# Differential attention: K turned by VectorE in 32x32 blocks instead of by TensorE

## The chip, the cores and the metric

The kernel runs on 1 core of one Trainium2 chip. The metric is the time of one execution on the device, in microseconds (us). Engines are called PE (TensorE), DVE (VectorE), ACT (ScalarE), POOL (GpSimd) and SP (SyncE).

## The reference, cut to what matters

The program is a stack of three blocks on 256 tokens of width 1024: two blocks of feed-forward, attention, feed-forward, and a third with two kinds of attention and a convolved feed-forward. The change touches one stage, the differential attention of the first block. Everything is float32.

```python
def _diff_attention(h, w_in, w_out, lam_vecs, subln_g, layer_idx):
    b, s, _ = h.shape                      # 1, 256
    nh, dh = DIFF_HEADS, DIFF_HEAD_DIM     # 8, 64
    q, k, v = jnp.split(h @ w_in, 3, axis=-1)          # w_in: 1024 x 3072
    q = q.reshape(b, s, nh, 2, dh)
    k = k.reshape(b, s, nh, 2, dh)
    v = v.reshape(b, s, nh, 2 * dh)
    # rotary embedding on the first 16 of each 64 columns of q and k
    ...
    def block(qb):
        sc = jnp.einsum('bqhcd,bshcd->bhcqs', qb, k).astype(jnp.float32) * scale
        p = jax.nn.softmax(sc, axis=-1)
        a = (p[:, :, 0] - lam * p[:, :, 1]).astype(v.dtype)
        return jnp.einsum('bhqs,bshe->bqhe', a, v)
    o = _from_blocks(lax.map(block, _to_blocks(q)))
    o = _rmsnorm(o, subln_g) * (1.0 - lam_init)
    return o.reshape(b, s, nh * 2 * dh) @ w_out
```

## The kernel before, in words

All weights are streamed through a ring of six slots. A *unit* is 256 rows by 512 columns of a weight (128 partitions x 2 x 512). Each unit is split into a rounded part, cast by ACT (`hi`, line 289), and a rest, subtracted by DVE (`lo`, line 298), and PE multiplies in three passes (`mm3`, lines 306 to 308: 12 matmuls for a unit). The cast of unit n needs unit n-6 to be used up; the subtraction needs the cast; PE needs the subtraction. Each engine has its own instruction stream, written out by hand, and waits on semaphores in the order in which the code issues them.

The projection to Q, K and V has six chunks of 512 columns with four units each: chunks 0 and 1 are Q, 2 and 3 are K, 4 and 5 are V. `chunk_pe` multiplies the units of a chunk into two PSUM banks; `evac_act` (L887) and `evac_dve` (L894) move the two token tiles to `qkv`. Chunks 0, 2, 4 use the banks `Z` and `Z+1` (chunk 0 uses `Y`), chunks 3 and 5 `Z+2` and `Z+3`. The scores of attention are written to banks `Z` and `Z+1` too, so the first scores wait until chunk 4 has been moved out by both engines (`attn_pe` waits for counts of 5 on `s_qa` and `s_qv`).

Units are named here by their number in the stage, 0 to 23: chunk 4 is units 16 to 19, chunk 5 is units 20 to 23. ACT's and DVE's code prepares units six ahead of the chunk: in the place of chunk 4 stand the casts and subtractions of units 22 to 25 (24 and above belong to the next weight), then the evacuation of chunk 4.

Scores need Q and K with the head dimension on partitions. Q is already handled in blocks: when chunks 0 and 1 are out, DVE rotates Q (`rope_dve`, L1388 to L1391) and turns it with four instructions that transpose every 32x32 block (`q_turn0_dve`, L1198), and POOL moves the turned blocks to their places in 32 copies of 32 partitions x 256 (`q_move0_pool`, L1207). K is turned by PE: `qk_turn` (L969) makes 16 transposes of 128x128 into four PSUM banks after chunk 4, and `kT_act` (L990) and `kT_dve` (L998) copy the two halves of each bank, scaled, to `kT1` and `kT` with four instructions each. Then PE multiplies unit 20, then `attn_pe` begins. (`kT` and `kT1` are each half zero, since the two softmaxes of a head share one 128-row operand.)

`attn_pe` runs 16 tasks (8 heads x 2 query tiles) in a software pipeline: at step i PE makes scores i (L1033), does what `between(i)` holds, turns the probabilities of task i-2 (L1049) and multiplies those of task i-3 with V (L1065). DVE takes the row maximum (L1161), ACT the exponentials (L1116), DVE combines the two softmaxes (L1167 to L1170). `between(1)` is unit 21, `between(3, 5, 7, 9)` are halves of units 22 and 23. DVE subtracts unit 26 just ahead of the first maximum.

## Time and profile before

| | |
|---|---|
| time, median of 3 runs | 1353.74 us (1353.26 to 1353.77) |
| the profiled execution | 1353.73 us |
| its span (first to last instruction) | 1351.9 us |
| PE busy | 1341.6 us, 99% |
| DVE busy | 1055.0 us, 78% |
| ACT busy | 779.5 us, 58% |
| POOL busy | 235.3 us, 17% |
| the projection and attention of the first block | from about 194 to 291 us of the span |

The 1.8 us between the span and the execution's time lie before the first instruction and after the last. The profile's page gives shares over the whole span; what one stage does is read from the timelines of its engines, and there each row has the start in us from the span's start, the length, the line in the kernel, what is written and read, and in brackets the idle time ahead of it with what ended it. A row with xN merges N like instructions that stand one behind the other.

### The profile page before, as it was taken

What the parts mean: (1) busy time and instruction counts of PE and PEld (TensorE: products, weight loads), DVE (VectorE), ACT (ScalarE), POOL (GpSimd) and SP (SyncE); (2) the same over time, 40 slices, a digit from 0 to 9 for tenths busy, and PEclk for the clock granted to TensorE, in tenths of its full rate; (3) what the DMA queues carried; (4) which work ended last, traced back from release to release, by engine and by line L of the source; (5) the groups of instructions that cost most, each with busy time, mean ns of one, the idle gap of its engine ahead of it and who ended that gap; (6) DMA issues with size and microseconds to landing.
All of it is one profiled execution on the core that took longest, in us unless ns stands there. A gap on an engine that the chain in (4) does not pass through costs nothing.

```text
span 1351.9 us, 20912 instructions
## 1 busy us (share of the span) xinstructions
PE 1341.6 (99%) x6297; PEld 1120.3 (83%) x6297; DVE 1055.0 (78%) x1886; ACT 779.5 (58%) x1394; POOL 235.3 (17%) x403
## 2 busy tenths in 40 slices
PE   8999999999999999999999999999999999999999
PEld 7888888878888888888888888888888998888887
DVE  6888877877888878888776878888768876688885
ACT  7444465677444465444566864444555675588884
POOL 2322214211111000000017100000013200033331
PEclk9999999999999999999999999999999999999999
DMA  9976747425656647556656446666675623565561
GB/s 299 255 212 204 229 131 250 137 63 176 209 189 192 212 133 234 192 186 196 208 187 203 125 147 215 197 196 193 202 220 148 196 92 109 181 193 186 186 195 68
DMA packets 193434, 248.45 MB, mean 184 GB/s; under 512 B 17242, under 2 KB 135270, under 8 KB 193251
## 3 DMA queue, kind: packets, MB, share of 16 engines
q1 hardware_dynamic: 189856, 242.38, 56.5%
q0 software_dynamic: 3408, 5.33, 1.6%
q8 instruction: 30, 0.49, 0.2%
q14 instruction: 25, 0.20, 0.0%
q10 hardware_dynamic: 115, 0.05, 0.0%
HBM read 244.40 MB, written 1.18 MB: 182 GB/s over the span
## 4 chain that ended last, share of the span: by engine, by line
PE 96%; DVE 1%; ACT 1%; issue 1%; DMA 0%; SPq 0%; ACTq 0%; DVEq 0%
PE ps L306 26%; PE ps L307 26%; PE ps L308 26%; PE ps L343 2%; PE ps L333 2%; PE ps L336 2%; PE ps L1033 2%; PE ps L435 1%; PE ps L433 1%; PE ps L434 1%; PE ps L1065 1%; PE ps L358 1%; PE ps L1049 1%; PE ps L969 1%; PE ps L388 1%
## 5 line engine op out<-in xcount | busy, mean ns | idle before, releaser
L298 DVE TENSOR_TENSOR wlo<-raw,whi 128x1024 fp32r<-128x1024 f32 (+2 forms) x454 | 547.3, 1228 | 139.7 <-ACT whi L289 137.3
L289 ACT CAST whi<-raw 128x1024 fp32r<-128x1024 f32 (+2 forms) x453 | 463.7, 1043 | 270.4 <-PE ps L308 261.1
L306 PE MATMUL ps<-whi,xhi 128*128 128x512 f32 (+1 forms) x1200 | 467.5, 390 | 0.0
L308 PE MATMUL ps<-whi,xlo 128*128 128x512 f32 (+1 forms) x1200 | 463.9, 387 | 0.0
L307 PE MATMUL ps<-wlo,xhi 128*128 128x512 f32 (+1 forms) x1200 | 463.7, 386 | 0.0
L308 PEld LDWEIGHTS ps<-whi,xlo 128*128 128x128 f32 x1200 | 225.3, 188 | 44.0
L306 PEld LDWEIGHTS ps<-whi,xhi 128*128 128x128 f32 x1200 | 225.4, 188 | 42.9
L307 PEld LDWEIGHTS ps<-wlo,xhi 128*128 128x128 f32 x1200 | 225.4, 188 | 42.8
L803 DVE STREAM_TRANSPOSE qkv<-qkv 32x128 f32<-32x128 f32 x576 | 174.3, 303 | 8.0
L306 PE MATMUL ps<-whi,thi 128*128 128x512 f32 x384 | 149.6, 390 | 0.0
L308 PE MATMUL ps<-whi,tlo 128*128 128x512 f32 x384 | 149.4, 389 | 0.0
L307 PE MATMUL ps<-wlo,thi 128*128 128x512 f32 x384 | 149.4, 389 | 0.0
L612 POOL TENSOR_SCALAR ry<-ssy 128x1 f32<-128x1 f32 x12 | 3.6, 302 | 489.5 <-ACT sqa L597 489.5
L756 ACT CAST thi<-qkv 128x256 fp32r<-128x256 f32 x72 | 25.7, 404 | 103.8 <-DVE qkv L803 103.8
L306 PEld LDWEIGHTS ps<-whi,thi 128*128 128x128 f32 x384 | 72.1, 188 | 15.4 <-ACT qkv L1428 0.5
L308 PEld LDWEIGHTS ps<-whi,tlo 128*128 128x128 f32 x384 | 72.1, 188 | 15.0
L307 PEld LDWEIGHTS ps<-wlo,thi 128*128 128x128 f32 x384 | 72.1, 188 | 14.8
L1500 POOL COPY qkv<-qkv 32x128 f32<-32x128 f32 x144 | 59.5, 413 | 95.2 <-DVE qkv L1543 89.6
L747 ACT ACTIVATE qkv<-ps,rx 128x256 f32<-128x256 f32 x88 | 37.0, 472 | 67.7 <-PE ps L308 66.4
L787 DVE SCALAR_TENSOR_TENSOR qkv<-ps,rx,qkv 128x256 f32<-128x256 f32 x88 | 38.5, 480 | 38.4 <-ACT qkv L747 38.4
L1647 POOL DMA_DIRECT2D aux<-rpb_scratch x64 | 35.3, 559 | 77.6 <-DVE qkv L803 73.3
L343 PE MATMUL ps<-whi,xlo 128*128 128x512 f32 x128 | 38.5, 402 | 0.0
(238 smaller groups left out, 1356.5 us busy)
## 6 DMA issues: line engine op xcount, KB each, us to landing
raw<-in_ffn_wg_dram SPq DMA_DIRECT2D x176, 256.0 KB, 3.3
raw<-in_ffn_wu_dram SPq DMA_DIRECT2D x176, 256.0 KB, 4.0
raw<-in_ffn_wd_dram SPq DMA_DIRECT2D x176, 256.0 KB, 2.9
raw<-in_w_ffn_up_dram SPq DMA_DIRECT2D x88, 256.0 KB, 3.6
raw<-in_diff_w_in_dram SPq DMA_DIRECT2D x48, 256.0 KB, 3.6
raw<-in_na_w_in_dram SPq DMA_DIRECT2D x48, 256.0 KB, 3.3
raw<-in_w_in_dram SPq DMA_DIRECT2D x48, 256.0 KB, 3.5
raw<-in_w_ffn_down_dram SPq DMA_DIRECT2D x44, 256.0 KB, 3.4
```

Of the source, the lines that this page charges most:

```text
L289: nc.scalar.copy(whi[:, s, :, 0:w], raw[:, s, :, 0:w]).then_inc(s_hi, 1)
L298: nc.vector.tensor_tensor(wlo[:, s, :, 0:w], raw[:, s, :, 0:w], whi[:, s, :, 0:w].bitcast(F32), ALU.subtract).then_inc(s_lo, 1)
L306: nc.tensor.matmul(o, ahi[:, c], whi[:, s, i, b], start=start, stop=False)
L307: nc.tensor.matmul(o, ahi[:, c], wlo[:, s, i, b], start=False, stop=False)
L308: last = nc.tensor.matmul(o, alo[:, c], whi[:, s, i, b], start=False, stop=stop)
L333: nc.tensor.matmul(o, xhi[:, 2 * j + i, c], whi[:, s, i], start=j == 0 and i == 0, stop=False)
L343: last = nc.tensor.matmul(o, xlo[:, 2 * j + i, c], whi[:, s, i], start=False, stop=j == UP - 1 and i == 1)
L747: nc.scalar.activation(silu[:, t], ps[:, base + t, 0:FC], ACT.Silu, scale=rx[:, t:t + 1]).then_inc(s_si, 1)
L787: nc.vector.scalar_tensor_tensor(out=hs[:, t], in0=ps[:, base + t, FC:2 * FC], scalar=rx[:, t:t + 1], in1=silu[:, t], op0=ALU.mult, op1=AL ...
L803: ins = nc.vector.transpose(hT[32 * q:32 * q + 32].rearrange("p j (t c) -> p j t c", t=NT)[:, :, :, 32 * i:32 * i + 32], hs[32 * i:32 * i ...
L1500: ins = nc.gpsimd.tensor_copy(up_to(0, q, i), up_blocks(0, q, i))
L1647: pool.dma_start(nab[cc::16, :, w], src).then_inc(s_nab, 16)
```

## The change

K of the differential attention is no longer turned by PE. DVE transposes K in 32x32 blocks, in place in `qkv`, with four instructions of 128x512 right after K's rotation, ahead of the subtractions of units 22 to 25 and of the evacuation of chunk 4 (`k_turn0_dve`). The turned blocks are moved, scaled, to `kT` and `kT1` in 32 instructions of 32 partitions x 256: 6 by POOL behind its 32 copies of Q, 14 by ACT between the casts of units 23 and 24, 12 by DVE right behind the transposes. `kT_act` and `kT_dve` are no longer called in this stage (the four plus four copies from PSUM). PE multiplies units 20 and 21 ahead of the first scores; `between(1)` is empty. The other lines of the diff only count a shared semaphore anew, since the first stage no longer adds to it.

```diff
         def attn_pe(pe, m, kind, between):
...
-                if i % 4 == 0:
-                    pe.wait_ge(s_ktv, 4 * m + p // 2 + 1)
-                    pe.wait_ge(s_kta, 4 * m + p // 2 + 1)
+                if kind == "diff" and i == 0:
+                    pe.wait_ge(s_kmp, 1)
+                    pe.wait_ge(s_kma, 1)
+                    pe.wait_ge(s_kmv, 1)
+                if kind == "b2" and i % 4 == 0:
+                    pe.wait_ge(s_ktv, 4 + p // 2 + 1)
+                    pe.wait_ge(s_kta, 4 + p // 2 + 1)
...
+        def k_turn0_dve(dve):
+            dve.wait_ge(s_qr, 2)
+            for t in range(NT):
+                for c0 in (D, D + 512):
+                    k = qkv[:, t, c0:c0 + 512]
+                    nc.vector.transpose(k, k).then_inc(s_kb0, 1)
+
+        def k_block(t, i, q):
+            to, cols = (kT, kT1)[q // 2], slice(t * P + 32 * i, t * P + 32 * (i + 1))
+            return (to[32 * q:32 * q + 32, :, cols],
+                    qkv[32 * i:32 * i + 32, t, D:2 * D].rearrange("p (a b c) -> p a b c", a=8, c=32)[:, :, q])
+
+        def k_move0(eng, quadrants, move, done):
+            eng.wait_ge(s_kz, 2)
+            for t in range(NT):
+                eng.wait_ge(s_kb0, 2 * t + 2)
+                for i, q in quadrants:
+                    ins = move(*k_block(t, i, q))
+            ins.then_inc(done, 1)
+
+        def k_move0_pool(pool):
+            k_move0(pool, [(i, 0) for i in range(3)],
+                    lambda o, k: nc.gpsimd.tensor_scalar(o, k, HD ** -0.5, None, ALU.mult), s_kmp)
+
+        def k_move0_act(act):
+            k_move0(act, [(3, 0), (0, 2), (1, 2)] + [(i, 1) for i in range(4)],
+                    lambda o, k: nc.scalar.activation(o, k, ACT.Copy, scale=HD ** -0.5), s_kma)
+
+        def k_move0_dve(dve):
+            k_move0(dve, [(2, 2), (3, 2)] + [(i, 3) for i in range(4)],
+                    lambda o, k: nc.vector.tensor_scalar(o, k, HD ** -0.5, None, ALU.mult), s_kmv)
...
             q_move0_pool(pool)
+            k_move0_pool(pool)
...
             def qkv_act(m, n0, r):
-                for e in range(5):
+                for e in range(4):
                     tops_act(act, n0 + UP * e)
                     evac_act(act, m, n0, e, r, IN_ORDER)
-                kT_act(act, m)
+                tops_act(act, n0 + UP * 4, range(2))
+                k_move0_act(act)
+                tops_act(act, n0 + UP * 4, range(2, UP))
+                evac_act(act, m, n0, 4, r, IN_ORDER)
                 tops_act(act, n0 + UP * 5, range(1))
...
                         if e == 1:
                             q_turn0_dve(dve)
+                        else:
+                            k_turn0_dve(dve)
+                            k_move0_dve(dve)
                 tops_dve(dve, n0 + UP * 4)
                 evac_dve(dve, m, n0, 4, r, IN_ORDER)
-                kT_dve(dve, m)
                 tops_dve(dve, n0 + UP * 5, range(1))
...
-                pe.wait_ge(s_qr, 2)
                 pe.wait_ge(s_cst2, 16)
-                pe.wait_ge(s_qa, 6 * m + 4)
-                pe.wait_ge(s_qv, 6 * m + 4)
-                qk_turn(pe, m, kind, 1)
-                chunk_pe(pe, m, n0, 5, range(1))
+                chunk_pe(pe, m, n0, 5, range(2))
                 pe.wait_ge(s_qm0, 1)
...
                 def between(i):
-                    if i == 1:
-                        chunk_pe(pe, m, n0, 5, range(1, 2))
```

On DVE, between the end of K's rotation (L1391) and the first row maxima (L1161), stood before:

```order
L1391 TENSOR_TENSOR qkv<-sqa 128x16x16 [waits dve_step]
L298 TENSOR_TENSOR wlo<-raw,whi 128x1024 [waits hi_done] x4
L894 TENSOR_SCALAR qkv<-ps,rx 128x512 [waits unit_used]
L998 TENSOR_SCALAR kT<-ps 64x512 [waits qk_transposed] x4
L298 TENSOR_TENSOR wlo<-raw,whi 128x1024 [waits hi_done]
L1161 TENSOR_REDUCE nmx<-ps 128x2 [waits scores_done] x2
```

The same place now (lines of the changed kernel: L1431 is the rotation, L1211 the transposes, L1238 the moves, L302 the subtraction, L898 the evacuation, L1166 the maximum):

```order
L1431 TENSOR_TENSOR qkv<-sqa 128x16x16 [waits dve_step]
L1211 STREAM_TRANSPOSE qkv<-qkv 128x512 [waits qkv_ready]
L1211 STREAM_TRANSPOSE qkv<-qkv 128x512 x3
L1238 TENSOR_SCALAR qo<-qkv 32x8x32 [waits first_key_blocks_transposed,kT_rest_zero]
L1238 TENSOR_SCALAR qo<-qkv 32x8x32 x5
L1238 TENSOR_SCALAR qo<-qkv 32x8x32 [waits first_key_blocks_transposed]
L1238 TENSOR_SCALAR qo<-qkv 32x8x32 x5
L302 TENSOR_TENSOR wlo<-raw,whi 128x1024 [waits hi_done] x4
L898 TENSOR_SCALAR qkv<-ps,rx 128x512 [waits unit_used]
L302 TENSOR_TENSOR wlo<-raw,whi 128x1024 [waits hi_done]
L1166 TENSOR_REDUCE nmx<-ps 128x2 [waits scores_done] x2
```

Sixteen instructions came in ahead of the four subtractions and the evacuation of chunk 4, and the four copies behind that evacuation went out.

On PE, from the end of chunk 4 to the third scores, stood before (L306 to L308 are one weight unit's matmuls, L1033 is scores; rows that repeat a unit's three lines are left out):

```order
L969 MATMUL ps<-cst,qkv 128x128 [waits chunk_evac_act,chunk_evac_dve,consts_landed,qkv_ready]
L969 MATMUL ps<-cst,qkv 128x128 x15
L306 MATMUL ps<-whi,xhi 128x512 [waits lo_done,chunk_evac_dve,chunk_evac_act]
...
L1033 MATMUL ps<-kT,qo 128x256 [waits chunk_evac_dve,kT_ready,chunk_evac_act,kT1_ready,kT_rest_zero,first_queries_moved]
L1033 MATMUL ps<-qo 128x256
L1033 MATMUL ps<-kT,qo 128x256
L1033 MATMUL ps<-qo 128x256
L306 MATMUL ps<-whi,xhi 128x512 [waits lo_done,chunk_evac_dve,chunk_evac_act]
...
L1033 MATMUL ps<-kT,qo 128x256 [waits exp_done]
```

What stands there now, behind the matmuls of units 20 and 21 (L1038 is scores, L1054 the turn of the probabilities):

```order
L1038 MATMUL ps<-kT,qo 128x256 [waits first_keys_moved_by_pool,chunk_evac_dve,first_keys_moved_by_act,chunk_evac_act,first_keys_moved_by_dve,kT_rest_zero,first_queries_moved]
L1038 MATMUL ps<-qo 128x256
L1038 MATMUL ps<-kT,qo 128x256
L1038 MATMUL ps<-qo 128x256
L1038 MATMUL ps<-kT,qo 128x256 [waits exp_done]
L1038 MATMUL ps<-qo 128x256
L1054 MATMUL ps<-cst,ex 128x128 [waits probs_ready]
```

The transposes are gone, unit 21 moved from between scores 1 and scores 2 to ahead of scores 0, and from scores 0 to the first turn nothing stands between the steps of attention.

## Rows read from the trace of the kernel before

**Rows 1.** The page: PE's share, the clock by 40 slices, the chain's engines.
```profile
PE 1341.6 (99%) x6297; PEld 1120.3 (83%) x6297; DVE 1055.0 (78%) x1886; ACT 779.5 (58%) x1394; POOL 235.3 (17%) x403
...
PEclk9999999999999999999999999999999999999999
...
PE 96%; DVE 1%; ACT 1%; issue 1%; DMA 0%; SPq 0%; ACTq 0%; DVEq 0%
```

**Rows 2.** Timeline of PE, 247 to 258 us: start, length, what, idle before.
```profile
247.38 1.91 PE L969 MATMUL ps<-cst,qkv 128*128 128x128 f32 x16
249.04 0.48 PE L306 MATMUL ps<-whi,xhi 128*128 128x512 f32 x1
...
251.86 0.59 PE L1033 MATMUL ps<-kT,qo 128*128 128x256 f32 x2
...
253.40 0.58 PE L306 MATMUL ps<-whi,xhi 128*128 128x512 f32 x1
...
256.33 0.59 PE L1033 MATMUL ps<-kT,qo 128*128 128x256 f32 x2
...
257.25 0.41 PE L1049 MATMUL ps<-cst,ex 128*128 128x128 f32 x2
```

**Rows 3.** Timeline of DVE, 239 to 257 us.
```profile
239.83 0.64 DVE L1388 TENSOR_TENSOR sqa<-qkv,cst 128x256 f32<-128x256 f32 x1
...
243.74 3.89 DVE L298 TENSOR_TENSOR wlo<-raw,whi 128x1024 fp32r<-128x1024 f32 x3
...
249.85 0.75 DVE L894 TENSOR_SCALAR qkv<-ps,rx 128x512 f32<-128x512 f32 x1
250.52 2.46 DVE L998 TENSOR_SCALAR kT<-ps 64x512 f32<-64x512 f32 x4
...
254.34 1.28 DVE L1161 TENSOR_REDUCE nmx<-ps 128x2 f32<-128x512 f32 x2
256.11 0.16 DVE L1167 RECIPROCAL wgt<-rs 128x1 f32<-128x1 f32 x1 [0.49 <-ACT ex L1116]
...
256.62 0.48 DVE L1170 SCALAR_TENSOR_TENSOR ex<-ex,wgt 128x256 f32<-128x256 f32 x1
```

**Rows 4.** Timeline of ACT, 244 to 256 us.
```profile
244.91 1.05 ACT L289 CAST whi<-raw 128x1024 fp32r<-128x1024 f32 x1 [1.67 <-PE ps L308]
...
249.29 2.05 ACT L990 ACTIVATE qo<-ps 64x512 f32<-64x512 f32 x4
...
255.05 0.47 ACT L1116 ACTIVATE ex<-ps,nmx 128x256 f32<-128x256 f32 x1 [1.89 <-DVE nmx L1161]
```

**Rows 5.** Timeline of DVE, 204 to 222 us, before POOL moves Q.
```profile
204.94 4.63 DVE L298 TENSOR_TENSOR wlo<-raw,whi 128x1024 fp32r<-128x1024 f32 x4 [0.47 <-ACT whi L289]
...
218.06 0.42 DVE L1388 TENSOR_TENSOR sqa<-qkv,cst 128x256 f32<-128x256 f32 x1
...
221.21 2.49 DVE L1198 STREAM_TRANSPOSE aux<-qkv 128x512 f32<-128x512 f32 x4
```

**Rows 6.** Groups by line and form, whole span: count | busy us, mean ns.
```profile
L1435 ACT COPY qkv<-qkv 32x128 f32<-32x128 f32 x108 | 32.0, 296 | 1.4
...
L803 DVE STREAM_TRANSPOSE qkv<-qkv 32x128 f32<-32x128 f32 x576 | 174.3, 303 | 8.0
...
L1868 DVE CAST whi<-raw 128x1024 fp32r<-128x1024 f32 x1 | 0.7, 694 | 6.3 <-DMA raw<-in_ffn_wu_dram 6.3
...
L2024 DVE TENSOR_SCALAR aux<-ps 32x256 f32<-32x256 f32 x1 | 0.4, 416 | 0.0
```

**Rows 7.** POOL's 32 copies of Q (L1207): ns min/median/max, first and last start.
```profile
L1207 POOL COPY qo<-aux x32: 387/398/1407, 222.7 to 244.1; 32x256 f32<-32x256 f32 x32
```

**Rows 8.** Timeline of PE at the program's start.
```profile
2.67 2.50 PE L490 MATMUL ps<-cst 128*128 128x128 f32 x10 [2.67 <-DMA cst<-in_const_pack_dram]
...
5.30 1.11 PE L358 MATMUL ps<-cst,h 128*128 128x128 f32 x4
...
7.17 0.66 PE L358 MATMUL ps<-cst,h 128*128 128x128 f32 x4
```

More of the change, by code:

```diff
@@ L218, in build @@
         s_qm0 = sem("first_queries_moved")
+        s_kb0 = sem("first_key_blocks_transposed")
+        s_kmp = sem("first_keys_moved_by_pool")
+        s_kma = sem("first_keys_moved_by_act")
+        s_kmv = sem("first_keys_moved_by_dve")
         s_qb = sem("query_blocks_transposed")
@@ L973, in qT_act @@
             for bk in range(4):
-                act.wait_ge(s_qt, 8 + bk + 1)
+                act.wait_ge(s_qt, 4 + bk + 1)
                 if m == 2 and bk >= 2:
@@ L988, in kT_act @@
             for bk in range(4):
-                act.wait_ge(s_qt, 6 * m + bk + 1)
+                act.wait_ge(s_qt, 8 + bk + 1)
                 nc.scalar.activation(kT1[HD:P, 2 * bk:2 * bk + 2, :].rearrange("p k c -> p (k c)"), ps[HD:P, Y + bk],
-                                     ACT.Copy, scale=HD ** -0.5 if m == 0 else 1.0).then_inc(s_kta, 1)
+                                     ACT.Copy, scale=1.0).then_inc(s_kta, 1)
         def kT_dve(dve, m):
             for bk in range(4):
-                dve.wait_ge(s_qt, 6 * m + bk + 1)
+                dve.wait_ge(s_qt, 8 + bk + 1)
                 o, i = kT[0:HD, 2 * bk:2 * bk + 2, :].rearrange("p k c -> p (k c)"), ps[0:HD, Y + bk]
-                if m == 0:
-                    nc.vector.tensor_scalar(o, i, HD ** -0.5, None, ALU.mult).then_inc(s_ktv, 1)
-                else:
-                    nc.vector.tensor_copy(o, i).then_inc(s_ktv, 1)
+                nc.vector.tensor_copy(o, i).then_inc(s_ktv, 1)
         def pv_bank(half, t):
@@ L1037, in turn @@
                 p, t = TASKS[i]
-                if i == 0:
-                    pe.wait_ge(s_ktv, 4 * (m + 1))
-                    pe.wait_ge(s_kta, 4 * (m + 1))
+                if i == 0 and kind == "b2":
+                    pe.wait_ge(s_ktv, 8)
+                    pe.wait_ge(s_kta, 8)
                 if kind == "diff":
@@ L1231, in na_k_act @@
             for bk in range(4):
-                act.wait_ge(s_qt, 4 + bk + 1)
+                act.wait_ge(s_qt, bk + 1)
                 nc.scalar.activation(*by_column(slice(HD, P), bk), ACT.Copy, scale=HD ** -0.5).then_inc(s_kta, 1)
@@ L1236, in na_k_dve @@
             for bk in range(4):
-                dve.wait_ge(s_qt, 4 + bk + 1)
+                dve.wait_ge(s_qt, bk + 1)
                 nc.vector.tensor_scalar(*by_column(slice(0, HD), bk), HD ** -0.5, None, ALU.mult).then_inc(s_ktv, 1)
@@ L1264, in scores @@
                 if i % 4 == 0:
-                    pe.wait_ge(s_ktv, 4 + p // 2 + 1)
-                    pe.wait_ge(s_kta, 4 + p // 2 + 1)
+                    pe.wait_ge(s_ktv, p // 2 + 1)
+                    pe.wait_ge(s_kta, p // 2 + 1)
                 for q in range(2):
@@ L1274, in turn @@
                 if i == 0:
-                    pe.wait_ge(s_ktv, 8)
-                    pe.wait_ge(s_kta, 8)
+                    pe.wait_ge(s_ktv, 4)
+                    pe.wait_ge(s_kta, 4)
                 pe.wait_ge(s_a, b + i + 1)
@@ L2135, in na_qkv_pe @@
                 pe.wait_ge(s_qtd, 1)
-                pe.wait_ge(s_kta, 4 + 3)
-                pe.wait_ge(s_ktv, 4 + 3)
+                pe.wait_ge(s_kta, 3)
+                pe.wait_ge(s_ktv, 3)
                 chunk_pe(pe, 1, n0, 5, range(1))
```

## The prediction

> **What bounds the kernel now.** I read the page first, then the timelines of PE, DVE and ACT around the end of the K projection, then the groups of instructions for prices. The page shows PE busy for 99% of the span at an undiminished clock, and the chain that ended last is 96% PE [rows 1]. So time can only be won by taking work from PE, and is lost wherever PE is made to wait.
>
> In PE's timeline the 16 transposes of K start at 247.38 and unit 20 at 249.04: they cost 1.66 us. Unit 20 takes until 251.86 (2.82 us), scores 0 and 1 until 253.40, unit 21 until 256.33 (2.93 us), scores 2 follow, and the first turn of probabilities starts at 257.25. None of these rows has an idle time in front [rows 2]. At that first turn I compare the two kernels: by then both have done the same matmuls, but for the transposes, and behind it PE's instructions are the same. A shift of this point is a shift of the end.
>
> What to see in DVE's timeline: K's rotation ends and the next instruction starts at 243.74; the evacuation of chunk 4 runs from 249.85 to 250.60, 1.3 us ahead of the scores that wait for it. The maximum of scores 0 starts at 254.34, ACT's exponential at 255.05, DVE's reciprocal at 256.11, and the combined probabilities are out at 256.62 + 0.48 = 257.10 [rows 3, 4]. These 2.76 us from maximum to probabilities are a chain of latencies, and PE did not notice them because unit 21 stood beside them.
>
> **The change part by part.**
>
> *PE.* The transposes go (-1.66). Units 20 and 21 follow chunk 4 at once, so PE is ready for scores 0 at 247.38 + 2 x 2.82 = 253.0. The cover of the first softmax is spent by then.
>
> *DVE's transposes.* The four have the form of those of Q, which took 2.49 us [rows 5]. From 243.8 they end at 246.3. In place instead of into another tile is not shown; I allow 2.4 to 3.0.
>
> *DVE's twelve moves.* No row has a 32x256 operation from SBUF to SBUF with one source. From PSUM one took 0.416 us; a subtraction of 1024 elements takes 1.13 from one to the next (4.63 for four); but the one cast of 1024 elements with a single SBUF source took only 0.694 [rows 5, 6]. With (1.23 - 0.416) / 768 = 1.06 ns an element, where 1.23 is 4.63 less three steps of 1.13, the fixed part is 0.145; the cast then comes to (0.694 - 0.145) / 1024 = 0.54 ns an element. A move is 0.145 + 256 x 0.54 ns = 0.28. Instructions on 32 partitions do not overlap: 576 small transposes were busy for 174.3 us at 303 ns each, the full sum [rows 6]. So 0.30 each, 3.6 for twelve. Ends: 0.20 if they do overlap (2.4 in all), 0.43 at the PSUM row's price (5.2). I take 3.6, since the cast is the row nearest in source.
>
> The Trainium skill, "VectorE: DVE Perf Modes", says in "The perf-mode tier table" that a float32 tensor_scalar in SBUF runs at twice the rate, and in "Two Vector instructions with no wait between them" that an instruction whose input or output starts in another group of 32 partitions than the last one's is held until the earlier ones finish. By these rules the twelve cost the 3.6 taken; without the first 5.2, without the second 2.4. The cast and the small transposes agree.
>
> *POOL beside DVE.* The rotation of Q, without POOL, took from 218.06 to 221.21 (3.15); the same eight instructions for K, with POOL copying, took from 239.83 to 243.74 (3.91), 0.1 each more. The first instruction went from 0.42 to 0.64 [rows 3, 5]. POOL's own copies went from 0.39 up to 1.41 [rows 7]. POOL will be at its six K moves beside the first four or so of DVE's: 0.4. Ends 0 and 1.2. DVE is then through with the moves at 246.3 + 3.6 + 0.4 = 250.3.
>
> *What is queued behind the moves.* Four subtractions and the evacuation of chunk 4, on which the first scores wait: 4 x 1.13 + 0.75 = 5.3 [rows 3, 5]. The evacuation ends at 255.6, not at 250.60. Scores 0 start at about 255.7; PE, ready at 253.0, stands for 2.7 us. The four copies from PSUM that go (2.46) came behind the evacuation, so their removal frees nothing ahead of it.
>
> *ACT.* Fourteen moves: copies of 32x128 took 0.296 each without overlap [rows 6], and a cast of 1024 takes 1.05 [rows 4], so (1.05 - 0.296) / 896 = 0.84 ns an element and 0.40 for 256. Fourteen take 5.7. They start when half the transposes are done, at 245.2, and end at 250.9. Casts 24 and 25 follow to 253.0, the evacuation of its half to 253.8, cast 26 to 254.9. DVE's fourth subtraction wants cast 25 at 253.7: met by 0.7. At 0.30 a move ACT ends 1.4 earlier, at 0.50 1.4 later, and then DVE waits 0.7 for it.
>
> *POOL.* Its last copy of Q starts at 244.1 and is no longer in the way of subtractions. Six moves at 0.4 beside the transposes and after end by 248; at 1.41 each, from 245.2, they end at 253.7 [rows 7]. Both ends are ahead of 255.6, so POOL decides nothing.
>
> *From the evacuation to the first turn.* Subtraction 26 is still ahead of the maximum: from 255.55 with 1.13 it lets the maximum start at 256.7. The chain of 2.76 follows, now uncovered: probabilities at 259.45, the first turn at 259.6. Scores 2 fit beside it: exponential 0 is out at 256.7 + 1.77 = 258.5 (254.34 to 256.11 in rows 3), and they take 0.9.
>
> *The loads* of units 28 on are issued 6.6 us later, since they wait for the subtractions of units 22 on. Their slots are multiplied in steps 3 to 9 of attention, behind the point of comparison, so nothing wants them sooner.
>
> **The sum.** 259.6 - 257.25 = 2.35 us later. Read from PE: it waits 2.7 for the evacuation, 1.3 ahead of scores 2 (scores 1 are through at 255.7 + 1.54 = 257.2, exponential 0 at 258.5) and 0.2 ahead of the turn, 4.2 in all, against 1.66 won and some 0.1 of changeovers. On the execution's own 1353.73 that is 1356.1; the median of the runs shown is 1353.74, so nothing is to be converted. A change of 0.2% is 2.7 us, about what a measurement tells from none.
>
> **The rivals.**
>
> *The moves at the dear end.* At 0.43 each, all else as above, the first turn comes 1.6 later: 1357.7. For it: the only row with exactly this shape. Against: its source was PSUM, and the cast shows the faster rate for SBUF.
>
> *The clock falls.* PE would do 2.4 us of scores in the 6.6 us from 253.0 to 259.6. Before, the granted clock stayed at its upper level, 2.4 GHz, in every slice [rows 1]; but at the program's start, after 2.67 us without work, four transposes took 1.11 us where four alike took 0.66 from 7.17 on, which is the lower level, 1.2 GHz, in their pace [rows 8]. If PE works again 4.5 us at half pace (2.67 to 7.17), 2.2 are lost on top: 1358.3. Decisive is whether the two waits, of 2.7 and 1.3 us with scores between, count as rest.
>
> The Trainium skill, "TensorE: Matmul & The Clock Gate", Part 1, has it that the array falls back to half its clock after an idle stretch and needs sustained work to come back. Whether interrupted idleness like this one suffices no run here shows; by that rule taken strictly the forecast would become this rival.
>
> *All at the cheap end.* Moves of 0.20 on DVE and 0.30 on ACT, no disturbance: DVE is through at 248.7 and evacuates to 254.0, 1.6 earlier than forecast, so the turn is at 258.0: 1354.5. For it: big instructions do overlap by 0.1.
>
> *The evacuation is in time.* Then PE's 1.66 is won. Scores 0 at 253.0, maximum at 253.8, turn at 253.8 + 2.76 = 256.6, 0.65 earlier: 1353.1, the other side, and too little to be told. It decides from where DVE is through with its moves by 247.6 (253.0 less 5.3): 1.3 us for twelve, 0.11 each, under every row. Even with that, since the softmax lost its cover, the change cannot reach 0.2%.
>
> **How the numbers follow.** The forecast, with its own range of 1355.2 to 1357.1, has 0.54, of which 0.18 lie above 1356.4; the dear end 0.13; the clock 0.14; the cheap end 0.13; the evacuation in time 0.04; 0.02 is left for a gain that I do not see. Slower by over 0.2%: 0.18 + 0.13 + 0.14 = 0.45. Within: 0.36 + 0.13 + 0.04 = 0.53. Faster: 0.02. The range goes from inside the cheap end, 1353.8, to above the clock's case, 1359.0.
>
> **What would show it.** In the changed profile: no PE transposes after chunk 4; four DVE transposes of 2.5 us in all from 243.8; twelve moves to about 250; the evacuation ending near 255.6, and in front of scores 0 an idle time of PE of 2 to 3 us put down to DVE; a second one of 1 to 1.5 us ahead of scores 2, put down to ACT's exponential; the first turn near 259.6; from there every row shifted alike. The clock rival would show in scores of twice their length. The prediction is wrong if scores 0 start before 254, or if idle times later in attention shrink by more than 0.5 us in total.

## The result, and the profile after

The changed kernel takes 1359.43 us (median of 6 runs, 1358.83 to 1360.47), the kernel before 1353.76 beside it (6 runs, 1353.26 to 1354.07). The ratio is 1.0041, with a 95% interval of 1.0031 to 1.0050: slower by 5.7 us. The forecast was 1356.1, and 1359.43 lies just above the top of its range. The profiled execution took 1359.7 us with a span of 1357.9, 6.0 more than before, so its trace stands well for the loss. One execution of the experiments below, 1681.16 us at a mean granted clock of 0.753 in the second round of 36 extra matmuls, is left out of its kernel's median.

The page of the changed kernel, against [rows 1]: busy times of the engines, the granted clock in 40 slices, and the chain that ended last by engine.

```profile
PE 1342.9 (99%) x6281; PEld 1120.5 (83%) x6281; DVE 1059.1 (78%) x1898; ACT 782.7 (58%) x1404; POOL 239.6 (18%) x409
...
PEclk9999999899999999999999999999999999999999
...
PE 94%; ACT 2%; DVE 2%; issue 1%; DMA 0%; SPq 0%; ACTq 0%; DVEq 0%
```

PE has 16 instructions less and is busy 1.3 us *longer*. One slice of the clock shows 8 where all showed 9. Both point to the eighth slice, 238 to 272 us, where K is turned. The timeline of PE there, against [rows 2]:

```profile
252.81 0.39 PE L312 MATMUL ps<-whi,xlo 128*128 128x512 f32 x1
257.43 1.19 PE L1038 MATMUL ps<-kT,qo 128*128 128x256 f32 x2 [4.24 <-issue]
258.42 1.06 PE L1038 MATMUL ps<-qo 128*128 128x256 f32 x2
259.27 1.06 PE L1038 MATMUL ps<-kT,qo 128*128 128x256 f32 x2
260.13 1.06 PE L1038 MATMUL ps<-qo 128*128 128x256 f32 x2
261.31 1.22 PE L1038 MATMUL ps<-kT,qo 128*128 128x256 f32 x2
262.33 1.06 PE L1038 MATMUL ps<-qo 128*128 128x256 f32 x2
263.18 0.49 PE L1054 MATMUL ps<-cst,ex 128*128 128x128 f32 x2
263.51 0.60 PE L1038 MATMUL ps<-kT,qo 128*128 128x256 f32 x2
```

PE was through with unit 21 at 253.2, where the forecast had it (253.0). Then it stood for 4.24 us, not 2.7. And scores 0 to 2 took about twice their length, 1.19 for a pair where [rows 2] have 0.59; only at 263.51 is a pair back at 0.60. The first turn came at 263.18: 5.93 us later than before, where 2.35 was forecast. The last product with V of this attention starts at 298.93 (292.89 before), 6.0 later. So the whole loss but 0.1 is there by the first turn, and from there on the rows are shifted alike, as the forecast had it.

The windows of PE (columns: stretch, its length, PE busy and instructions, granted clock, share of the DMA engines, GB/s):

```profile
252.00:256.00 4.00, 1.20 (x6) 1.00 0.45 144
256.00:258.00 2.00, 0.57 (x2) 0.64 0.78 238
258.00:260.00 2.00, 2.00 (x6) 0.50 0.89 252
260.00:262.00 2.00, 1.87 (x5) 0.50 0.97 354
262.00:264.00 2.00, 2.00 (x9) 0.65 0.51 180
264.00:266.00 2.00, 2.00 (x12) 1.00 0.00 0
```

The granted clock was at its upper level, 2.4 GHz, when PE began to wait, fell to 0.50 (1.2 GHz) ahead of scores 0, and came back in the window of the first turn.

DVE's timeline, against [rows 3]:

```profile
244.07 2.49 DVE L1211 STREAM_TRANSPOSE qkv<-qkv 128x512 f32<-128x512 f32 x4
246.59 5.11 DVE L1238 TENSOR_SCALAR qo<-qkv 32x256 f32<-32x256 f32 x12
251.73 4.63 DVE L302 TENSOR_TENSOR wlo<-raw,whi 128x1024 fp32r<-128x1024 f32 x4
256.28 0.74 DVE L898 TENSOR_SCALAR qkv<-ps,rx 128x512 f32<-128x512 f32 x1
256.94 1.21 DVE L302 TENSOR_TENSOR wlo<-raw,whi 128x1024 fp32r<-128x1024 f32 x1
259.51 0.69 DVE L1166 TENSOR_REDUCE nmx<-ps 128x2 f32<-128x512 f32 x1 [1.36 <-PE ps L1038]
```

No idle time stands ahead of the evacuation (L898). It ends at 257.02, and scores 0 start 0.41 later: the wait that the timeline puts down to "issue" is for this evacuation. (With unit 21 put back, further down, the timeline names it.) Transposes (2.49) and subtractions (4.63) are as forecast; the moves took 5.11 instead of 3.6 + 0.4. DVE's moves as a line of their own (ns shortest, median, longest, then first and last start):

```profile
L1238 DVE TENSOR_SCALAR qo<-qkv x12: 285/438/457, 246.6 to 251.4; 32x256 f32<-32x256 f32 x12
```

And POOL's:

```profile
L1230 POOL TENSOR_SCALAR kT<-qkv x6: 838/840/883, 245.5 to 250.1; 32x256 f32<-32x256 f32 x6
```

DVE's shortest move, 0.285, is the one priced in the forecast. But POOL's six took 0.84 each where 0.4 was taken, so POOL was busy until 250.9, beside ten of DVE's twelve, and those took 0.44. ACT's fourteen took 5.98 (5.7 forecast), and its half of chunk 4 was out at 254.05, well ahead of DVE.

### The profile page after: what moved, and what is told of

Read it like the earlier page. It is cut to its first block, busy times and chain, and to the rows that moved or that the text cites. A ratio compares the mean times of both kernels' runs of the same rounds, so it can differ in the third digit from the quotient of the medians.

```text
span 1357.9 us, 20905 instructions
## 1 busy us (share of the span) xinstructions
PE 1342.9 (99%) x6281; PEld 1120.5 (83%) x6281; DVE 1059.1 (78%) x1898; ACT 782.7 (58%) x1404; POOL 239.6 (18%) x409
## 4 chain that ended last, share of the span: by engine, by line
PE 94%; ACT 2%; DVE 2%; issue 1%; DMA 0%; SPq 0%; ACTq 0%; DVEq 0%
PE ps L310 26%; PE ps L312 26%; PE ps L311 26%; PE ps L347 2%; PE ps L337 2%; PE ps L340 2%; PE ps L1038 2%; PE ps L439 1%; PE ps L437 1%; PE ps L438 1%; PE ps L1070 1%; PE ps L362 1%; PE ps L1054 1%; ACT whi L293 1%; PE ps L392 1%
## 5 line engine op out<-in xcount | busy, mean ns | idle before, releaser
L302 DVE TENSOR_TENSOR wlo<-raw,whi 128x1024 fp32r<-128x1024 f32 (+2 forms) x454 | 546.4, 1225 | 139.2 <-ACT whi L293 136.8
L312 PE MATMUL ps<-whi,xlo 128*128 128x512 f32 (+1 forms) x1200 | 463.9, 387 | 0.0
L312 PEld LDWEIGHTS ps<-whi,xlo 128*128 128x128 f32 x1200 | 225.3, 188 | 44.0
L312 PE MATMUL ps<-whi,tlo 128*128 128x512 f32 x384 | 149.4, 389 | 0.0
L312 PEld LDWEIGHTS ps<-whi,tlo 128*128 128x128 f32 x384 | 72.1, 188 | 15.1
```

Source lines behind the costliest of these rows:

```text
L302: nc.vector.tensor_tensor(wlo[:, s, :, 0:w], raw[:, s, :, 0:w], whi[:, s, :, 0:w].bitcast(F32), ALU.subtract).then_inc(s_lo, 1)
L312: last = nc.tensor.matmul(o, alo[:, c], whi[:, s, i, b], start=False, stop=stop)
```

## The experiments

"Before" is in each case the kernel before, run on the same chip: medians of 1354.03, 1354.06 and 1354.04 us in the three groups of runs. Experiments are edits of the changed kernel unless said otherwise. "PE's wait" lists PE's idle times of 0.15 us and more between the weight unit ahead of scores 0 and the first turn; "first turn" is the time in the trace at which the first turn of probabilities starts, 257.25 before.

| kernel | median us (range, runs) | ratio to before (95%) | PE's wait | first turn |
|---|---|---|---|---|
| changed, again | 1359.23 (1358.91 to 1359.88, 5) | 1.0039 (1.0026 to 1.0051) | 4.16 | 263.07 |
| 36 extra matmuls (18 calls) | 1358.23 (1357.60 to 1359.16, 7) | 1.0032 (1.0021 to 1.0044) | 0.17 + 0.97 | 261.38 |
| the same, again | 1358.81 (1357.92 to 1359.01, 5) | 1.0034 (1.0021 to 1.0047) | 0.97 | 261.41 |
| 72 extra matmuls (36 calls) | 1361.36 (1361.12 to 1363.14, 5) | 1.0056 (1.0042 to 1.0070) | 0.97 | 266.60 |
| POOL copies | 1357.52 (1356.80 to 1358.88, 7) | 1.0026 (1.0015 to 1.0038) | 3.06 + 0.40 + 0.15 | 261.39 |
| unit 21 back | 1361.51 (1360.60 to 1361.69, 5) | 1.0054 (1.0041 to 1.0067) | 6.89 | 264.88 |
| evacuation first | 1358.86 (1357.80 to 1359.41, 5) | 1.0035 (1.0021 to 1.0049) | 4.96 | 261.67 |
| only unit 21 | 1355.23 (1355.02 to 1355.42, 11) | 1.0009 (1.0000 to 1.0018) | 0.97 | 258.90 |
| spread | 1354.78 (1354.32 to 1355.24, 11) | 1.0005 (0.9996 to 1.0014) | 0.97 | 256.93 |
| spread, other steps | 1355.58 (1355.28 to 1356.24, 11) | 1.0012 (1.0003 to 1.0021) | 0.97 | 256.61 |
| with unit 21 halved | 1354.83 (1354.57 to 1355.49, 11) | 1.0006 (0.9997 to 1.0015) | 0.37 | 256.95 |
| with new shares | 1352.54 (1352.11 to 1353.49, 11) | 0.9989 (0.9980 to 0.9998) | none | 255.48 |

**Is the clock a cause of its own?** Theory: of the 5.93 us, some 1.8 are scores at the lower level. Rival: the scores are long because they meet something else (the DMA engines are 0.9 busy there). The test puts matmuls of a constant into PE's wait, which write to a bank that nobody reads.

```diff
                 chunk_pe(pe, m, n0, 5, range(2))
+                keep_warm(pe, 36, ps[:, Y + 1, 0:P])
```

> The changed kernel, with 36 matmuls of the identity (128x128, as at the program's start) put between unit 21 and scores 0, into a PSUM bank that is free there: 3.9 us of PE work inside the 4.6 us in which PE waits for the evacuation of chunk 4 (252.8 to 257.4). DVE's and ACT's streams stay as they are. Theory (DVE's queue makes PE wait, and the wait costs the clock as well): the granted clock stays at 2.4 GHz, scores take 0.43 an operand again instead of 0.86, the first turn comes at 261.0 instead of 263.2, time 1357.3. Rival (the lower clock lies beside waits for DVE and ACT and costs nothing): the first turn stays at 263, time 1359.4.

The size was wrong: each of the 36 is two matmuls, and 72 took 8.0 us (to 262.7), longer than the wait that they were to fill. Its stage was 1.6 late besides, and the trace shows that the edit has no part in it: PE waited for an input's load at the program's start, which the changed kernel's trace does not have.

```profile
8.17 1.11 PE L362 MATMUL ps<-cst,h 128*128 128x128 f32 x4 [0.98 <-DMA h<-in_x_dram]
```

The next matmuls also ran at half pace for longer (a pair of L392 took 1.05 to 1.20, where the changed kernel's take 0.66 to 0.73). At 182 us, long before the edited place, this kernel is already 1.6 behind the changed one (the same transposes at 183.94 and 182.31). The profiled execution was also the slowest of its five. This one says only that the clock stays up. With 18 in the place of 36:

> The changed kernel, with 18 of the identity's matmuls put between unit 21 and scores 0 (they take 0.22 us each at the upper clock, as 72 halves in 8.0 us showed): 4.0 us, within PE's wait for the evacuation of chunk 4. Theory (the lower clock has a price of its own beside the wait): scores 0 at 257.4 as without them, but at 2.4 GHz; the maximum at 258.2 instead of 259.5 and the first turn at 261.1 instead of 263.2, time 1357.4. Rival (the lower clock lies beside waits for DVE and ACT): the first turn stays at 263, 1359.4.

PE in the kernel with 18 calls (36 matmuls):

```profile
253.06 4.18 PE L494 MATMUL ps<-cst 128*128 128x128 f32 x36
257.40 0.67 PE L1038 MATMUL ps<-kT,qo 128*128 128x256 f32 x2 [0.17 <-issue]
...
260.34 0.70 PE L1038 MATMUL ps<-kT,qo 128*128 128x256 f32 x2 [0.97 <-ACT ex L1121]
...
261.38 0.44 PE L1054 MATMUL ps<-cst,ex 128*128 128x128 f32 x2
```

And its windows, same columns as above:

```profile
256.00:258.00 2.00, 1.83 (x15) 1.00 0.71 225
258.00:260.00 2.00, 1.37 (x7) 1.00 0.77 238
```

Scores 0 start at the same time (257.40, since the evacuation is as late as before), the DMA engines are as busy, but the clock stays at 1.00, a pair of scores takes 0.67, and the turn comes at 261.38 in place of 263.18. So in the profiled executions the rival has fallen. Both kernels were run once more:

> The changed kernel once more, to stand on one chip beside its version with 18 warming matmuls: 1359.4, clock at half from scores 0 to the first turn.

> The changed kernel with 18 warming matmuls once more, on one chip with the changed kernel alone. Theory (the clock has its own price): 1.5 to 2.0 us faster than that, 1357.6. Rival (it lies beside waits): equal within 0.3.

In the profiles the price is 1.80 and 1.66 us. In the timed runs it is less. Side by side in this round the medians are 1359.23 and 1358.81, only 0.42 apart, where 1.5 to 2.0 was expected: by that number alone the rival's 0.3 is nearer. Over all rounds the median of the 11 runs of the changed kernel is 1359.23, that of the 12 with the 36 matmuls 1358.48, 0.75 less, and the ranges overlap. The two traces of the kernel with the 36 matmuls are of two of its faster executions (1357.79 and 1357.92); the others go up to 1359.16 at a granted clock of 0.999 or 1.000, so something other than the clock spreads them. What that is no trace shows. Two of the next kernels, whose clock did not fall alike in each run, give a second, weak reading of the size.

**Is POOL's scaled move the cause of the slow moves on DVE?** Theory: yes, the six at 0.84 keep POOL beside DVE. Rival: the moves are slow by themselves or through ACT. POOL's moves become plain copies (K's blocks there stay unscaled).

```diff
-                    lambda o, k: nc.gpsimd.tensor_scalar(o, k, HD ** -0.5, None, ALU.mult), s_kmp)
+                    lambda o, k: nc.gpsimd.tensor_copy(o, k), s_kmp)
```

> The changed kernel, with POOL's six K moves as copies, which leaves the scaling of these blocks out. Theory (POOL's scaled moves of 0.84 us each disturb DVE's moves, 0.44 beside them and 0.29 alone): POOL is through at 248.1 instead of 250.95, DVE's moves take 0.44 four times and 0.29 eight times, 4.1 us instead of 5.1, the evacuation of chunk 4 ends 1.0 earlier, and the time falls by 1.0 to 1.5, to 1358.2. Rival (DVE's moves are slow by themselves, or by ACT's beside them): they keep 0.44, time 1359.4.

POOL's moves in this kernel, as a line of their own:

```profile
L1230 POOL COPY kT<-qkv x6: 390/390/392, 245.5 to 247.6; 32x256 f32<-32x256 f32 x6
```

And DVE's:

```profile
L1238 DVE TENSOR_SCALAR qo<-qkv x12: 284/290/420, 246.6 to 250.3; 32x256 f32<-32x256 f32 x12
```

POOL is through at 248.0, and DVE's moves are 0.42 only until then; the other eight take 0.29. DVE is through at 250.6 instead of 251.7, the forecast's 250.3 to within 0.3, and scores 0 start 1.2 earlier (256.23). ACT ran its moves throughout both, so it is not ACT. The time is 1.7 us less (1357.52 against 1359.23; 1.0 to 1.5 was expected), since the clock is also back sooner: 1.00 in the window from 260 to 262 us, where the changed kernel has 0.50.

In this kernel the clock did not fall alike in all runs. By their mean granted clocks the seven are 1356.80 and 1356.96 us at 1.000, 1357.33 and 1358.33 at 0.999, 1357.52 and 1357.67 at 0.998, 1358.88 at 0.997. The evacuation-first kernel below has 1357.80 and 1358.18 at 0.999, and 1358.86, 1359.30, 1359.41 at 0.997. So in the same program the runs with the lower mean are slower by 1.1 us (1358.0 at 0.997 to 0.998 against 1356.9 at 1.000) and by 1.2 (1359.2 at 0.997 against 1358.0 at 0.999): between the 0.75 and the 1.8. These are means of two or three runs each, in a kernel family that spreads by 1.6 us at an unfallen clock, and a mean of 0.999 does not tell for sure whether the clock fell here, as one run with the 36 matmuls has it too. The size in timed runs stays open between 0.4 and 1.8.

**What is unit 21 worth ahead of the scores?** It goes back behind scores 1, and all else stays.

```diff
-                chunk_pe(pe, m, n0, 5, range(2))
+                chunk_pe(pe, m, n0, 5, range(1))
...
                 def between(i):
+                    if i == 1:
+                        chunk_pe(pe, m, n0, 5, range(1, 2))
```

> The changed kernel with unit 21 back between scores 1 and 2, all else alike. Theory (with DVE's queue as it is PE has to wait for the evacuation, and a unit that waits behind it is then done at half the clock): PE idle from 250.3 to 257.4, scores 0 and 1 until 260.9, unit 21 until 264.7, first turn at 265.6 instead of 263.2, time 1361.8. Rival (to have unit 21 as cover for the softmax is worth its 2.7 us there too): first turn at 262 or sooner, 1358.

PE's timeline in this kernel:

```profile
257.34 1.19 PE L1038 MATMUL ps<-kT,qo 128*128 128x256 f32 x2 [6.89 <-DVE qkv L898]
...
264.88 0.38 PE L1054 MATMUL ps<-cst,ex 128*128 128x128 f32 x2
```

PE's timeline names what it waits for here: DVE's evacuation, L898, which ends at 257.02. Scores 0 come when they did in the changed kernel, and the wait is longer by unit 21. The turn is 0.7 ahead of what I expected, since the clock is back at 1.00 in the window from 262 us on, where the changed kernel has 0.65. So in the changed kernel that unit costs nothing: the wait would be there without it. Undoing this part alone makes it 2.1 to 2.3 us slower (1361.51 against 1359.43 and, in the same round, 1359.23).

The other half of that question is the part done alone: the kernel before, transposes on PE and all, with unit 21 ahead of the scores.

```diff
                 qk_turn(pe, m, kind, 1)
-                chunk_pe(pe, m, n0, 5, range(1))
+                chunk_pe(pe, m, n0, 5, range(2))
...
-                    if i == 1:
-                        chunk_pe(pe, m, n0, 5, range(1, 2))
```

> The kernel before (K turned by PE), with unit 21 ahead of scores 0 and nothing between scores 1 and 2. Theory (unit 21 covered the first softmax, so its move alone costs): scores 0 at 254.7, maximum at 255.5, probabilities 2.76 later, first turn at 258.3, 1.0 later than before: 1354.9, PE idle about 0.9 ahead of scores 2, clock undiminished. Rival (the move is free, all the cost comes from DVE's moves): first turn within 0.3 of 257.25, 1353.9.

PE's timeline (L1033 and L1049 are scores and turns, as in the kernel before):

```profile
254.92 0.59 PE L1033 MATMUL ps<-kT,qo 128*128 128x256 f32 x2
...
257.79 0.70 PE L1033 MATMUL ps<-kT,qo 128*128 128x256 f32 x2 [0.97 <-ACT ex L1116]
...
258.90 0.30 PE L1049 MATMUL ps<-cst,ex 128*128 128x128 f32 x1
```

Its stage runs 0.34 late already at chunk 4, so the first turn is 1.3 later than before by this alone, and the time 1.2 (1355.23 against 1354.03 to 1354.06). That is the uncovered softmax: 0.97 of waiting ahead of scores 2, and the rest in the rows beside the wait, where matmuls no longer overlap (the first pair of scores 2 takes 0.70 for 0.59). It is within 0.2% of before, with an interval that begins at 1.0000.

**Does the evacuation's place explain the wait?** Both engines move chunk 4 out ahead of the preparation of units 22 to 25 (DVE) and of units 24 and 25 (ACT).

```diff
+                evac_act(act, m, n0, 4, r, IN_ORDER)
                 tops_act(act, n0 + UP * 4, range(2, UP))
-                evac_act(act, m, n0, 4, r, IN_ORDER)
...
+                evac_dve(dve, m, n0, 4, r, IN_ORDER)
                 tops_dve(dve, n0 + UP * 4)
-                evac_dve(dve, m, n0, 4, r, IN_ORDER)
```

> The changed kernel, with both evacuations of chunk 4 right behind the K moves, ahead of the subtractions of units 22 to 25 (and casts 24 and 25), all else alike. Theory (what counts is DVE's whole queue up to the first maximum, since scores 2 hang on it too): scores 0 start at 252.9 without a wait, but the maximum of scores 0 stands behind five subtractions and comes at 258.0, so PE's wait only moves to ahead of scores 2; with the clock at half after it the first turn is at 261, time 1357.5. Rival (the late evacuation alone is the cause): the first turn comes at 256.7 to 257.5, time 1353.3 to 1354.

PE in this kernel:

```profile
252.95 0.59 PE L1038 MATMUL ps<-kT,qo 128*128 128x256 f32 x2
...
259.80 1.22 PE L1038 MATMUL ps<-kT,qo 128*128 128x256 f32 x2 [4.96 <-ACT ex L1121]
...
261.67 0.64 PE L1054 MATMUL ps<-cst,ex 128*128 128x128 f32 x2
```

DVE:

```profile
251.67 0.75 DVE L898 TENSOR_SCALAR qkv<-ps,rx 128x512 f32<-128x512 f32 x1
252.34 5.75 DVE L302 TENSOR_TENSOR wlo<-raw,whi 128x1024 fp32r<-128x1024 f32 x5
258.01 1.28 DVE L1166 TENSOR_REDUCE nmx<-ps 128x2 f32<-128x512 f32 x2
```

Scores 0 start at once, at 252.95. But now five subtractions stand ahead of the first maximum, which starts at 258.01, and PE waits 4.96 for the exponential instead of 4.24 for the evacuation. The clock falls again, and half pace outlasts the first turn: scores 3, at 262.10, still take 1.06 a pair. So the turn comes 0.7 and the time 1.4 us after what was expected. The work on DVE's queue is what PE waits for, and the place of the evacuation only says at which instruction.

**Can the subtractions wait?** Units 22 and 23 are multiplied at steps 3 to 9 of attention, units 24 on behind it. So as well as the evacuation first, DVE keeps only the subtraction of unit 22 there. Those of units 23 to 26 go between the tasks of attention, where those of 27 to 29 already were: seven in all, one each at steps 2, 4 to 8 and 17 (ACT's casts 26 to 29 at steps 3, 4, 6 and 16).

```diff
-                tops_dve(dve, n0 + UP * 4)
                 evac_dve(dve, m, n0, 4, r, IN_ORDER)
-                tops_dve(dve, n0 + UP * 5, range(1))
+                tops_dve(dve, n0 + UP * 4, range(1))
...
+                    if i in (2, 4, 5, 6, 7, 8, 17):
+                        lo(dve, n0 + UP * 4 + RING + (2, 4, 5, 6, 7, 8, 17).index(i) + 1)
```

> The changed kernel, with the evacuations of chunk 4 right behind the K moves, only the subtraction of unit 22 ahead of the first maximum, and the subtractions of units 23 to 28 in steps 2 and 4 to 8 of attention (casts 26 and 27 in steps 3 and 4). Theory (the queue ahead of the first maximum is the cause): scores 0 at 252.9, maximum at 253.9, first turn at 256.9, clock at 2.4 GHz throughout, 0.4 earlier than the kernel before: 1353.3. Rival (the turned blocks themselves, their disturbance or late readiness, cost the time): PE still waits over 2 us ahead of scores 0, time over 1356.

PE's timeline:

```profile
253.04 0.59 PE L1038 MATMUL ps<-kT,qo 128*128 128x256 f32 x2
...
255.90 0.70 PE L1038 MATMUL ps<-kT,qo 128*128 128x256 f32 x2 [0.97 <-ACT ex L1121]
...
266.34 0.44 PE L1054 MATMUL ps<-cst,ex 128*128 128x128 f32 x2 [0.43 <-DVE ex L1175]
...
271.61 0.44 PE L1054 MATMUL ps<-cst,ex 128*128 128x128 f32 x2 [0.61 <-DVE ex L1175]
```

This shows the cause: with DVE's queue out of the way the change costs 4.7 us less (1354.78 against 1359.43), and before and after are the same within the measurement. ACT's cast of unit 26 went too, but it was not what counted: in the evacuation-first kernel ACT had stood idle for 3.83 us ahead of its first exponential, waiting for DVE's maximum. The first turn is at 256.93, 0.3 *ahead* of before. The time is still 1.5 over the 1353.3 expected. The gain is given back in the loop, where the late subtractions make PE wait 0.43 and 0.61 for the combined probabilities; the last product with V starts 1.0 later than before (293.87). I held the places of the subtractions to be at fault and tried steps 2, 3, 5, 7, 9, 13 and 17:

> As the version with the evacuations first and the subtractions spread over attention, but with the subtractions of units 23 to 29 in steps 2, 3, 5, 7, 9, 13 and 17, where PE has weight units of its own in steps 3, 5, 7 and 9. Theory (in that version PE waited 0.43 and 0.61 us at turns because subtractions stood in steps 4, 6 and 8 of DVE's queue): those two waits go, PE's attention ends 1.0 earlier, 1353.7. Rival (the waits come from ACT's casts 26 and 27 in steps 3 and 4): they stay, 1354.8.

Two of PE's rows:

```profile
261.88 0.33 PE L1054 MATMUL ps<-cst,ex 128*128 128x128 f32 x1 [0.89 <-DVE ex L1175]
...
284.14 0.44 PE L1054 MATMUL ps<-cst,ex 128*128 128x128 f32 x2 [0.94 <-DVE ex L1175]
```

The two waits went, but others of 0.89 and 0.94 came in their place, and the time rose by 0.8 where it was to fall by 1. Steps 2 and 13 still held subtractions with no weight unit on PE beside them. That a subtraction of 1.2 us on DVE is too much at such a step is a reading of the two kernels; the last kernel below, which has none there before step 17, bears it out.

**A version that beats both?** Two kernels. The first takes the steps of the last one and halves unit 21, one half ahead of the scores and one behind scores 1 as cover; the scale of K goes into the evacuations of its chunks, so that all moves are plain copies.

```diff
-                chunk_pe(pe, m, n0, 5, range(2))
+                chunk_pe(pe, m, n0, 5, range(1))
+                last_chunk_half(pe, n0 + UP * 5 + 1, 1, 0, Z + 2, Z + 3)
...
+                    if i == 1:
+                        last_chunk_half(pe, n0 + UP * 5 + 1, 1, 1, Z + 2, Z + 3)
```

> As the version before in this list, and: the scaling of K is put into the evacuations of chunks 2 and 3 (by a scaled copy of the norm's factor), so all 32 K moves are plain copies and POOL's take 0.4 us; and unit 21 is split, half ahead of scores 0, half between scores 1 and 2. Theory (disturbance by POOL costs DVE's moves 1.0 to 1.5 us; the chain from the evacuation through the first softmax sets the first turn): DVE is through with its moves at 250.6, evacuation at 251.3, scores 0 at 251.7 without a wait, maximum at 252.5, first turn at 255.5, against 257.25 before: 1352.0 to 1352.4. Rival (something else in the queue, such as ACT's casts, takes the place): first turn at 257 or later, 1354.

1354.83: no better than the spread, and over the 1352.0 to 1352.4 expected. It lost 0.37 ahead of scores 0, to ACT, and kept waits of 0.88, 0.41 and 0.94 in the loop. Its first turn of 256.95 stands for less than it seems: this trace is of one of its two slowest executions and ran 0.7 behind that of the changed kernel from the program's start on (183.00 for 182.31 at the landmark above), so the turn was won and the loop lost it again. The second shares out the sixteen moves of each token tile anew, 4 to DVE, 6 to ACT, 6 to POOL (8, 12 and 12 in all), and puts the subtractions at steps 3, 5, 7 and 9, where halves of units 22 and 23 stand on PE as cover, and three at 17.

```diff
+                    if i in (3, 5, 7, 9):
+                        lo(dve, n0 + UP * 4 + RING + (i - 1) // 2)
+                    if i == 17:
+                        for j in (5, 6, 7):
+                            lo(dve, n0 + UP * 4 + RING + j)
```

> As the version with split unit 21 and K scaled in the evacuations, with the K moves dealt out anew (POOL 12, ACT 12, DVE 8) and the subtractions of units 23 to 26 in steps 3, 5, 7 and 9 of attention, where PE has weight units, those of 27 to 29 behind the last step. Theory (subtractions in steps without weight units held up the turns by 0.9, 0.4 and 0.9 us, and the saving of 1.2 at the first turn was lost there): DVE's moves end at 250.0, evacuations at 250.8 and 251.3, first turn at 255.4, no idle of 0.9 later; 1352.1 to 1352.5. Rival (attention's loop has no room for four subtractions more on DVE wherever they stand): the idle times only move, 1354.5.

PE's timeline in this kernel (L1047 is scores, L312 the half of unit 21, L1063 the turn):

```profile
251.52 0.59 PE L1047 MATMUL ps<-kT,qo 128*128 128x256 f32 x2
...
253.05 0.58 PE L312 MATMUL ps<-whi,xhi 128*128 128x512 f32 x1
...
254.62 0.59 PE L1047 MATMUL ps<-kT,qo 128*128 128x256 f32 x2
255.48 0.38 PE L1063 MATMUL ps<-cst,ex 128*128 128x128 f32 x2
```

DVE's (L1247 is the moves, L904 the evacuation, L1175 the maximum):

```profile
246.44 3.36 DVE L1247 COPY qo<-qkv 32x256 f32<-32x256 f32 x8
249.82 0.75 DVE L904 TENSOR_SCALAR qkv<-ps,rx 128x512 f32<-128x512 f32 x1
...
252.58 0.69 DVE L1175 TENSOR_REDUCE nmx<-ps 128x2 f32<-128x512 f32 x1 [0.87 <-PE ps L1047]
```

The moves still take 0.42 each beside POOL, but there are eight. The evacuation ends at 250.6, as before [rows 3], scores 0 follow with no wait, and the first turn is 1.77 ahead of before, as much as the transposes cost (1.66). Of this the loop keeps 1.4: the last product with V starts at 291.45. PE's idle there is 0.32, 0.41, 0.21, 0.41 and 0.43, against 0.24, 0.16, 0.21, 0.42 and 0.46 before. Which of the three steps (the halves of unit 21, the shares, the places of the subtractions) brings how much was not taken apart. The time is 1352.54, 1.5 us under before (ratio 0.9989, 0.9980 to 0.9998) and 6.7 to 6.9 under the changed kernel (1359.23 and 1359.43).

## Why the prediction was wrong, point by point

The direction and the mechanism were right: DVE's queue makes the evacuation late, and PE, which nothing else can occupy, waits. What failed is the size of two terms: the disturbance of DVE's moves by POOL, taken at 0.4, and the fall of PE's clock, left out of the sum at nothing and put among the rivals. With them the turn came at 263.18 instead of 259.6. The 3.58 us are:

- **DVE's moves, +1.1.** The step "POOL will be at its six K moves beside the first four or so of DVE's: 0.4" had POOL's moves at 0.4 by the price of copies [rows 7]. They are scaled, and take 0.84; so ten of twelve DVE moves were disturbed, at 0.15 each, 1.5 in all. That is over the upper end given (1.2). The sentence "so POOL decides nothing" held for POOL's own end only. The plain-copy kernel shows it: 4.0 instead of 5.1. The undisturbed price was right (0.28 calculated, 0.285 to 0.290 measured), and so was one behind the other: twelve took 5.11 in all at a median of 0.438. The dear end, 0.43 each, came about, but for another reason than the rival had.
- **The clock, +1.8 in the profile.** This is the rival with a chance of 0.14. It was decided by whether waits of 2.7 and 1.3 us with scores between would count as rest. They were 4.24 and 0.13, and the clock fell. In the timed runs the term lies between 0.4 and 1.8; only the profile's size is well shown. Had the moves been as forecast, the wait would have been some 3.1 (4.24 less 1.1), and in the plain-copy kernel, with 3.06 in its trace, the mean clock was below 1.000 in five runs of seven. So the clock would probably have fallen even then, and the rival deserved more than 0.14: its own row, [rows 8], had half pace after 2.67 us.
- **From the evacuation to the scores, +0.3.** I took 0.1; PE started 0.41 after it (0.32 in the unit-21-back kernel and in the changed kernel's second trace).
- **Later start and changeovers, +0.3.** DVE's transposes ended at 246.56 for 246.3; 0.2 of it is the stage itself, which was that much late at chunk 4 and already at 182 us (182.31 for 182.13), so it comes from the program's start and not from the change.

What held: the transposes on DVE (2.49 in place as into another tile), the 5.3 behind the moves (5.29), PE ready at 253.0 (253.2), ACT in time (14 moves in 5.98, its evacuation at 254.05 for 253.8), and from scores 0 to the turn 3.98 at the upper clock (261.38 less 257.40) for 3.9. The second wait of PE, 1 to 1.5 ahead of scores 2, was 0.97 where the clock stayed up and 0.13 in the changed kernel, whose slow scores filled it. Waits later in attention did not shrink: 0.25, 0.15, 0.21, 0.42 and 0.43 for 0.24, 0.16, 0.21, 0.42 and 0.46. The "cheap end" and "in time" rivals need DVE through with its moves at 248.7 and 247.6; it was at 251.7. The sum of "in time" was also too short by 0.3: it had the maximum 0.8 behind the start of scores 0, where the spread kernel has 1.06 (253.04 to 254.10) and the turn at 256.93 for 256.6.

The Trainium skill, "TensorE: Matmul & The Clock Gate", Part 1, has the array fall to half its clock after idleness and want sustained work to return. The trace agrees: 1.00 before the wait of 4.24 us, 0.50 in scores 0 to 2. That an interrupted idleness can do it too, no run here tells apart, since each fall had one long wait in it.

## What to carry to other kernels

Work taken from the busy engine is worth only what the queue that receives it can give: count what stands on that queue ahead of the next thing the busy engine wants, and move the removable part of it (here the four subtractions of units 23 to 26) along with the change, to places where the busy engine has cover. Price each helper's instruction by its operation, not by its shape alone, since a slow helper also disturbs its neighbour for as long as it runs. And when a forecast has PE stand for about 3 us, as in the plain-copy kernel (3.06, clock fallen in its trace), take the fall of its clock into the sum, not among the rivals.

## What the runs showed of the hardware

- POOL scales 32x256 in 0.84 us and copies it in 0.39.
- DVE's one-source move of 32x256 in SBUF takes 0.285 to 0.290 with POOL idle, 0.42 beside POOL's copies, 0.44 beside its scaled moves. POOL's copies were not stretched by them (390 to 392 ns), while beside DVE's other work they had gone up to 1.41 us [rows 7]. DVE's transposes took 2.49 for K, partly beside POOL, as for Q without it [rows 5].
- ACT's 32x256 moves take 0.415 and follow at 0.427: no overlap.
- In the traces the clock fell where PE had waited 3.06, 4.16, 4.24, 4.96 and 6.89 us, and in none whose longest wait there was 0.97. Nothing between 0.97 and 3.06 was run.
- Matmuls of a constant keep it up at no cost to the scores, as long as they end with the wait: 36 took 4.18 us and the turn came 1.8 earlier; 72 took 8.0, and the turn came 3.4 later, 1.8 of it from them, since 1.6 was there from the program's start.
- The traces lie some tenths of a microsecond apart from the program's start on, one 0.7 and one 1.6 (at the same transposes: 182.31, 183.00 and 183.94), so a shift of that size must be read from a common point near it.
